# Key and value up-projections as three-pass products of split halves

## The edit

Both products become three-pass products. ScalarE writes the rounded parts of the transposed latents (CKH), of the keys' weights (UKH) and, after the last query job, of the values' weights (UVH2). VectorE writes the remainders in place: of the latents before its first top-k round, taking over the draining of the two `ct` banks; of the keys' weights just before the rounds of query tile 3; of the values' weights after those rounds. TensorE waits for `kv_low` 1 ahead of the keys and for `kv_low` 2 ahead of the values. (`CKH` lies in free columns of C, `UKH` over the spent indexer queries, `UVH2` in `wb[0]`.)

```diff
@@ plan_jobs
             for cc in range(2):
-                jobs.add("act", "ct", cc)
+                jobs.add("dve", "ct", cc)
@@ buffers and semaphores
+        CKH, UKH, UVH2 = cut(C, 7936, 2, T), cut(C, 0, 2 * HEADS, HD), wbh[0]
+        kv_high, kv_low, ck_high = sem("kv_high"), sem("kv_low"), sem("ck_high")
@@ scalar
                     weights_high("b", 1, 3)
                     for cc in range(2):
-                        copy_job(CKT[:, cc, :], "ct", cc)
+                        s.activation(rounded(CKH[:, cc, :]), take(jobs["ct", cc]), ACT.Copy).then_inc(ck_high, 1)
+                    act.wait_ge(wb_full[WB_UK % RING], 16 * (WB_UK // RING + 1))
+                    s.activation(rounded(UKH), UKW, ACT.Copy).then_inc(kv_high, 1)
                     act.wait_ge(rl_used, n)
                     for h in range(HEADS):
                         copy_job(QO[:, h, :], "q", h, scale=float(HD) ** -0.5)
+                    act.wait_ge(wb_full[WB_UV % RING], 16 * (WB_UV // RING + 1))
+                    s.activation(rounded(UVH2), wbh[WB_UV % RING], ACT.Copy).then_inc(kv_high, 1)
                     for h in range(HEADS):
                         copy_job(KT[:, h, :], "k", h)
@@ attention (tensor)
-            need_wb(WB_UK)
-            uk = UKW
+            pe.wait_ge(kv_low, 1)
             drained(pe, jobs["ct", 1])
+
+            def split_sum(bank, left, right):
+
+                for cc in range(2):
+                    (left_high, left_low), (right_high, right_low) = left(cc), right(cc)
+                    mm(bank, rounded(left_high), rounded(right_high), start=(cc == 0), stop=False)
+                    mm(bank, rounded(left_high), rounded(right_low), start=False, stop=False)
+                    last = mm(bank, rounded(left_low), rounded(right_high), start=False, stop=(cc == 1))
+                return last
+
             for h in range(HEADS):
-                bank = open_job("k", h)
-                for cc in range(2):
-                    last = mm(bank, uk[:, 2 * h + cc, :], CKT[:, cc, :], start=(cc == 0), stop=(cc == 1))
-                last.then_inc(job_done, 1)
-            need_wb(WB_UV)
-            uv = wbh[WB_UV % RING].rearrange("p (h c) d -> p h c d", c=2)
+                split_sum(open_job("k", h), lambda cc: (UKH[:, 2 * h + cc, :], UKW[:, 2 * h + cc, :]),
+                          lambda cc: (CKH[:, cc, :], CKT[:, cc, :])).then_inc(job_done, 1)
+            pe.wait_ge(kv_low, 2)
+            uvh, uvl = (w.rearrange("p (h c) d -> p h c d", c=2) for w in (UVH2, wbh[WB_UV % RING]))
             for kt in range(NT):
                 for hg in range(2):
                     bank = open_job("v", kt, hg).rearrange("p (h d) -> p h d", h=4)
-                    for cc in range(2):
-                        last = mm(bank, CKT[:, cc, kt * P:(kt + 1) * P], uv[:, 4 * hg:4 * hg + 4, cc, :],
-                                  start=(cc == 0), stop=(cc == 1))
-                    last.then_inc(job_done, 1)
+                    cols, heads = slice(kt * P, (kt + 1) * P), slice(4 * hg, 4 * hg + 4)
+                    split_sum(bank, lambda cc: (CKH[:, cc, cols], CKT[:, cc, cols]),
+                              lambda cc: (uvh[:, heads, cc, :], uvl[:, heads, cc, :])).then_inc(job_done, 1)
@@ attention_v (vector)
+            for cc in range(2):
+                dve.wait_ge(ck_high, cc + 1)
+                v.tensor_tensor(rounded(CKT[:, cc, :]), take("ct", cc), rounded(CKH[:, cc, :]), ALU.subtract).then_inc(job_v, 1)
             for qt in range(1, NT):
                 if qt == 2:
                     weights_low("b", 1, 3)
+                if qt == 3:
+                    dve.wait_ge(kv_high, 1)
+                    v.tensor_tensor(rounded(UKW), UKW, rounded(UKH), ALU.subtract).then_inc(kv_low, 1)
                 dve.wait_ge(sel_mask, qt + 1)
                 for _ in range(TOPK // 8):
                     link(v.max(m8[:], SEL[qt]))
                     link(v.match_replace(SEL[qt], m8[:], SEL[qt], TAKEN))
                 link(v.tensor_scalar(SEL[qt], SEL[qt], TAKEN / 10, -BIG, ALU.is_gt, ALU.mult))
+            dve.wait_ge(kv_high, 2)
+            v.tensor_tensor(rounded(wbh[WB_UV % RING]), wbh[WB_UV % RING], rounded(UVH2), ALU.subtract).then_inc(kv_low, 1)
```

## The program it belongs to

```python
def dsa_attention(x, w_in, kv_g, w_uk, w_uv, w_out):
    proj = x @ w_in
    q, c_kv, q_idx, k_idx, w_idx = jnp.split(proj, SPLITS_B, axis=-1)
    c_kv = _rms_norm(c_kv, kv_g)                           # latents: 512 x 256
    q_lat = jnp.einsum('blhd,hcd->blhc', q, w_uk) * ATT_HEAD_DIM ** -0.5
    ...
        score = jnp.einsum('bqhs,bqh->bqs', rel, wi_b)     # indexer
        score = jnp.where(causal[None], score, -jnp.inf)
        _, idx = lax.top_k(score, k_sel)                   # 128 keys per query
        c_sel = jax.vmap(lambda c, i: c[i])(c_kv, idx)
        logits = jnp.einsum('bqhc,bqkc->bqhk', ql_b, c_sel)
        ...                                                # masked softmax
        return jnp.einsum('bqhk,bqkc->bqhc', probs, c_sel)
    ...
    o = jnp.einsum('blhc,hcd->blhd', o, w_uv).reshape(bsz, seq, Q_WIDTH)
    return o @ w_out
```

## Where the time went without the edit

| | |
|---|---|
| median of 3 runs | 1179.49 us (1179.13 to 1181.81) |
| profiled execution: time / span | 1177.0 us / 1175.2 us |
| busy in the span: PE / DVE / ACT / POOL | 84% / 39% / 27% / 21% |
| PE busy, 600 to 680 us | 79.87 of 80 us |
| DVE busy, 620 to 680 us | 56.30 of 60 us |
| one fp32r matmul, 128x512 (L1056 with A, in the attention) | 391 ns, records overlap |
| weight remainder, VectorE, 128x1024 (L1477) | 1218 ns, 56 of them |
| rounded weight copy, ScalarE, 128x1024 (L737) | 1047 ns, 56 of them |
| VectorE copy from PSUM, 128x512 (L1346) | 692 ns |
| first logits start (PE L984) | 682.98 us |
| weights of the values, issue to landing | 6.7 us |

### Its profile

The page is one execution under the profiler, slowest core; times in us unless marked ns, Lnnn a source line. Parts: engine busy times, 40 slices in busy tenths (PEclk is TensorE's granted clock), DMA queues, the critical chain, the costliest instruction groups (busy, mean ns, idle before and its releaser), DMA issues.

```text
span 1175.2 us, 14950 instructions
## 1 busy us (share of the span) xinstructions
PE 989.0 (84%) x5700; PEld 661.4 (56%) x5700; DVE 459.0 (39%) x835; ACT 318.9 (27%) x569; POOL 245.5 (21%) x356
## 2 busy tenths in 40 slices
PE   5999998798788888297999989898798778888398
PEld 4887785454444444186868557785454434444176
DVE  3348546021111111774359967546121111111573
ACT  3422313221122212313351355312221211212321
POOL 0002011342223221154100000012242222321135
PEclk9999997898999999598999999897899999989689
DMA  9524119699999999427322200119699999999601
GB/s 345 180 72 173 61 58 421 222 375 392 392 394 392 391 397 389 165 84 247 93 71 72 108 1 1 37 54 383 216 382 384 390 389 397 383 391 387 248 16 57
DMA packets 63718, 282.30 MB, mean 240 GB/s; under 512 B 17072, under 2 KB 20272, under 8 KB 47280
## 3 DMA queue, kind: packets, MB, share of 16 engines
q1 hardware_dynamic: 44896, 253.80, 56.1%
q0 software_dynamic: 11392, 21.00, 5.5%
q10 hardware_dynamic: 7376, 6.76, 1.8%
HBM read 275.23 MB, written 23.07 MB: 254 GB/s over the span
## 4 chain that ended last, share of the span: by engine, by line
PE 55%; DMA 30%; DVE 7%; issue 4%; ACT 2%; POOL 1%; SPq 1%; POOLq 0%; DVEq 0%
DMA wa<-in_e_w_in 28%; PE ps L1056 9%; PE ps L1058 9%; PE ps L1057 9%; PE ps L1167 9%; PE ps L1181 4%; PE ps L1031 3%; PE ps L1159 1%; PE ps L1005 1%; PE ps L1042 1%; PE ps L947 1%; PE ps L972 1%; PE ps L964 1%; PE ps L1151 1%; DMA B<-x_rows,idx_tok 1%
## 5 line engine op out<-in xcount | busy, mean ns | idle before, releaser
L1167 PE MATMUL ps<-wa,XT 128*64 128x256 f32 x1984 | 253.1, 413 | 75.8 <-DMA wa<-in_e_w_in 73.2
L1167 PEld LDWEIGHTS ps<-wa,XT 128*64 128x64 f32 x1984 | 154.1, 149 | 196.0 <-issue 97.5
L1550 DVE TENSOR_TENSOR XT<-XT,ps 128x128 f32<-128x128 f32 x64 | 18.5, 288 | 391.4 <-ACT XT L848 391.4
L1181 PE MATMUL ps<-wb,XT 128*64 128x512 f32 x496 | 119.7, 605 | 0.0
L844 ACT ACTIVATE XT<-ps 128x256 f32<-128x256 f32 x64 | 24.5, 383 | 291.8 <-PE ps L1167 291.8
L560 POOL TENSOR_SCALAR rstd<-mv 128x1 f32<-128x1 f32 x20 | 26.3, 1313 | 363.7 <-DVE mv L1484 363.7
L1058 PE MATMUL ps<-wb_r,XT_r 128*128 128x512 f32 x256 | 101.8, 398 | 0.0
L1031 PE MATMUL ps<-ident,X 128*128 128x128 f32 x192 | 31.5, 319 | 64.6 <-issue 39.3
L1553 DVE COPY B<-ps 64x512 f32<-64x512 f32 x64 | 44.4, 694 | 76.7 <-PE ps L1181 76.7
L1477 DVE TENSOR_TENSOR wa_r<-wa,wb_r 128x1024 fp32r<-128x1024 f32 x56 | 66.0, 1218 | 13.7 <-ACT wb_r L737 13.6
L605 POOL DMA_INDIRECT y_rows<-B,sts x60 | 56.2, 937 | 49.5 <-POOL sts L636 48.3
(11 more groups left out here) (225 smaller groups left out, 1604.7 us busy)
## 6 DMA issues: line engine op xcount, KB each, us to landing
wa<-in_e_w_in SPq DMA_DIRECT2D x62, 2048.0 KB, 26.8
wb<-in_e_w_out SPq DMA_DIRECT2D x62, 1024.0 KB, 21.4
wa<-in_ple_gw SPq DMA_DIRECT2D x4, 2048.0 KB, 25.1
wa<-y_rows SPq DMA_DIRECT2D x8, 1024.0 KB, 8.0
wa<-in_a_w_in SPq DMA_DIRECT2D x3, 2048.0 KB, 13.8
wa<-in_b_w_in SPq DMA_DIRECT2D x3, 2048.0 KB, 8.7
wa<-in_a_w_out SPq DMA_DIRECT2D x2, 2048.0 KB, 7.9
x_rows<-C ACTq DMA_DIRECT2D x8, 512.0 KB, 2.9
```

The costliest lines, as they stand in the source:

```text
L1167: last = mm(ps[n * BLK:(n + 1) * BLK, 2 + k, 0:FF], XGT[k][:, c, :], tile[:, c, n * FF:(n + 1) * FF], start=(c == 0), stop=(c == KD - 1))
L1181: last = mm(ps[n * BLK:(n + 1) * BLK, 4 + 2 * k + n, :], HT[k][:, c, :], tile[:, c, n * BANK:(n + 1) * BANK], start=(c == 0), stop=(c == 1))
```

## Expected

TensorE sets the pace but must now wait twice for VectorE, whose top-k rounds and subtractions delay the values: 1179.5 + 16.6 (delay) + 2.7 (clock) = 1198.8 us; 1198.5 us was predicted, range 1193 to 1203.

## On the chip

Slower: a run takes 1.3% more time than it did.

The changed kernel takes 1196.32 us (median of 4 runs, 1193.77 to 1196.72) against 1180.29 us for the kernel before in the same comparison: ratio 1.0130, 95% interval 1.0113 to 1.0146, so 16.0 us slower. The forecast was 1198.5 us, range 1193 to 1203.

A forecast was written before the change was run, and what follows sets the result against it.

The forecast's parts named there:

- TensorE's own work shrinks: Keys and values products on TensorE: 48 split matmuls take 10.9 us instead of 13.7, 2.8 us less, twice.
- VectorE's first delay: Before VectorE's first top-k round: waiting for ScalarE's rounded latents and subtracting them makes the rounds start 4.6 us later.
- The size of the weights' subtractions: VectorE's remainder of the keys' 128x2048 weights: worth two 1218 ns subtractions, 2.4 us.
- The start of the values: Values' product on TensorE: starts only after the values' remainder at 688.7 us, 19.4 us later than before.
- TensorE's pause: On TensorE ahead of the values: by their start it has paused for 16 us.
- The clock after the pause: TensorE after its pause: 1.2 GHz for over 5 us after the restart, costing half that stretch, about 2.7 us.
- Nothing later should give this back: Softmax, output projection and the experts' weight stream follow in series, so the whole 16.6 + 2.7 us stays.
- The sum: Whole kernel: 1179.5 us before, plus 16.6 for the delay and 2.7 for the clock, makes 1198.8 us.
- The other side: VectorE's subtractions fit its waits, values need not wait for its rounds; only TensorE's 5.6 us count: 1173.9 us; faster: 0.03.

## Review

### Why the prediction was right, and where it was off

- **The main cause.** The time was lost because VectorE, which works in order, got the subtraction that the values' product needs behind all of its top-k rounds. TensorE ended the keys at 675.75 us and could start the values only at 690.08, 14.33 us later, 0.05 us after that subtraction ended at 690.03. With this one subtraction moved between the rounds, nothing else changed, the kernel took 1181.83 us instead of 1196.32 (1.0033 and 1.0130 times the kernel before, each measured beside it). The prediction had named this queue and this wait. The Trainium skill states, in "PSUM — Partial Sum Buffer", section "Engine vs sequencer instructions", that the queues of ScalarE, VectorE and GpSimd are strict FIFO (first in, first out); the traces here agree for VectorE, most plainly in this 14.33 us, and for ScalarE; none here tests GpSimd.

- **TensorE's own work shrinks: right.** The prediction took 0.23 us for a rounded pass against 0.86 us (two records of 0.43) for a plain float32 matmul, so 10.9 us instead of 13.7 for each product. In the undisturbed part the passes start 0.227 us apart. With all subtractions left out and ScalarE's copy moved out of the way, the first logits came 5.7 us earlier than before, and the kernel took 1175.27 us, 0.43% faster than the kernel before.

- **VectorE's first delay: right.** Its rounds were forecast to start 4.6 us late, as it waits for ScalarE's rounded latents. From the marker (VectorE's first indexer addition, 597.91 us before, 599.51 after) they start 4.7 us later, with 3.48 us of waiting and 1.29 us of subtraction ahead of them. Not foreseen was that this also delays remainders of query weights, for which TensorE paused 1.67 us among the queries; the later wait for the keys' weights hid it. With these subtractions put after the fourth round the stretch from the marker to VectorE's first maxima of the logits shrank by 3.3 us; the times of that kernel (ratio 1.0122, interval 1.0092 to 1.0153) are too spread to show it.

- **The size of the weights' subtractions: nearly right.** Taken as 2.4 us from rows half as wide, each took 2.29 us. The Trainium skill, "VectorE: DVE Perf Modes", section "The TRN2 errata — SBUF-src ops pay a fixed extra latency per instruction", gives (N+151)/0.96 ns for a float32 add of N elements, 2291 ns for 2048; the trace has 2293 for the subtraction, so it agrees.

- **The start of the values: right.** Forecast 19.4 us later than before, measured 690.08 against 669.24, of which 1.60 us lay ahead of the attention: 19.2 us. The first maxima came 18.0 us later, where 16.6 us for the delay and 2.7 us for the clock made 19.3. TensorE's pause was put at 16 us and was 14.33: after its 3.90 us wait the keys ran partly at half clock and took 12.6 us instead of 10.9, for which the prediction had no term. The pause behind them swallowed this.

- **The clock after the pause: right in kind, too large.** TensorE ran at 1.2 GHz after the 14.33 us pause, but the values took 12.6 us (690.08 to 702.68) where 48 passes at full clock take 10.9: 1.7 us, not 2.7. The price was taken from the start of the output projection in the kernel before, where half clock lasted over 5 us; here it ended 3 to 4 us after the restart. For that stretch 2.7 us was right: it took 19.63 us there, and 16.97 us in the three kernels of this case whose clock stayed at 1.00 there. What failed is carrying it to another pause. The Trainium skill, "TensorE: Matmul & The Clock Gate", section "Wait — 56ns, not 53.3ns?", has 426.7 ns between matmuls of 512 columns at 1.2 GHz and 215.7 ns at 2.4 GHz; the trace shows 0.43 us, as stated, and 0.227, somewhat more.

- **"Nothing later should give this back": wrong by about 2 to 3 us, in part open.** Of the 18.0 us at the first maxima, 15.2 are left at the end of the profiled run (1192.0 - 599.51 against 1175.2 - 597.91), and 16.0 in the medians. 1.1 us of it is the clock in the output projection, from its first matmul to the next transposes: 19.63 us before, with half clock from the first matmul on, and 18.55 us in the changed kernel, where TensorE restarted with the clock still at 1.00 and was at 0.50 for a shorter stretch. So the kernel before had paid there a price that the changed one paid only in part. The other 1.8 us go behind these transposes, in the experts and the last stage: 413.1 us against 414.9, where the seven profiled kernels of this case lie between 413.1 and 415.4. No run isolates this part, and executions of one and the same kernel differ by as much (the kernel before: 1172.81 to 1182.13 us over 25 runs), so it may be chance.

- **The sum.** By its own terms the prediction came to 1198.8 us, and it gave 1198.5 without a reason for the difference. Measured were 1196.32 us, 16.0 above the kernel before where the terms have 19.3. The terms that were too large are the clock (2.7 us for 1.7) and what was taken to be left at the end (all of it, where 2 to 3 us went).

- **The other side, 1173.9 us if VectorE's subtractions fit into its waits: not what happened, nor what the best order gives.** With the values' subtraction between the last rounds and the latents' after the fourth round, the kernel took 1178.84 us, ratio 1.0003. The subtractions add 5.9 us to VectorE (1.29 + 2 x 2.29), its gap before the logits had been 4.29, and the first maxima come 1.3 us late, not early: close to the 1.6 us by which the new work exceeds the gap. The price of 1173.9 us counted TensorE's 5.6 us as if VectorE had slack for them; even with no subtraction at all, VectorE's rounds cut TensorE's gain to 4.2 us at the first maxima.

- **Not foreseen: ScalarE's queue.** It got the rounded copy of the values' weights, a wait for a transfer, ahead of the copies that empty the keys' banks. In the changed kernel this cost nothing, since the keys started late anyway. With the subtractions left out it cost TensorE 3.46 us and the clock after it, and the kernel took 1179.68 us, no faster than before; with the copy after the fourth key it took 1175.27.

### What to carry to other kernels

When a cheaper product needs a preparation on another engine, look at where that preparation stands in the engine's queue before you count what either costs: here 2.29 us of subtraction behind 24.7 us of independent rounds made a pause of 14 us, and the same instruction between the rounds made none. Check the engines that drain as well: a wait for a late transfer ahead of copies that free banks stalls the producer as soon as it fills its banks. And a saving on one engine is worth only what the next engine in line has to spare: TensorE's 5.6 us met a VectorE with a gap of 4.3 us and 5.9 us of new work, which in the best order measured here came to nothing.

### What the runs showed of the hardware

- A plain float32 matmul of 128x512 shows as two records 0.43 us apart at full clock, 0.86 us in all; three passes over split halves take 0.68 us. The split is the cheaper product on TensorE, by 0.18 us for each, though it is three matmuls for one.
- Every pause of TensorE ahead of or among the keys, 2.34 to 3.90 us long in five traces, was followed by half clock, but not at the same point. In the changed kernel the first matmul after 3.90 us was already slow, and so it was after 2.40 us in another; after 3.88, 3.46 and 2.34 us the first ones still ran at or near full speed, and the clock fell while TensorE was busy again. The pause of 1.67 us among the queries left the clock at 1.00.
- The price of one and the same pause varies from run to run. Ahead of the output projection TensorE's records show 3.05 us without work in all seven traces. The clock was at 0.50 from the first matmul on in one, fell a little later in three and stayed at 1.00 in three; from there to the next transposes it took 19.63 us, 18.55 to 18.57 and 16.96 to 16.97 us.
